# Two weight units asked for ahead instead of three, in a weight-streaming transformer layer

**Profile.** One profiled execution on the slowest core, in us unless ns is written; L12 is line 12 of the kernel. 1 busy time (PEld: TensorE's weight loads), 2 busy tenths in 40 slices (PEclk: granted clock), 3 DMA queues, 4 the chain that ended last, 5 costly groups with the idle time before them and its releaser, 6 DMA issues.

```text
span 849.8 us, 7205 instructions; the slowest of 8 cores (844.2 to 849.8 us)
## 1 busy us (share of the span) xinstructions
PE 692.9 (82%) x2612; PEld 432.1 (51%) x2612; DVE 564.1 (66%) x487; ACT 320.3 (38%) x335; POOL 5.1 (1%) x18
## 2 busy tenths in 40 slices
PE   6977986996798999698787777677878787887876
PEld 2733332376757784123555554444556554555554
DVE  3667767666477683318869776776666866666675
ACT  2440011041311210003265445345556666556563
POOL 1000000000000000000000000000000000000000
PEclk9868889899998999999698897798999999999999
DMA  9999999999999999999999999999999999999997
GB/s 277 333 338 338 334 334 337 333 317 329 329 334 328 331 334 330 329 333 336 331 336 335 338 330 335 338 334 336 337 331 336 340 336 338 338 335 336 334 336 244
DMA packets 39257, 280.54 MB, mean 330 GB/s; under 512 B 4403, under 2 KB 4787, under 8 KB 5302
## 3 DMA queue, kind: packets, MB, share of 16 engines
q1 hardware_dynamic: 38832, 279.72, 98.9%
q10 hardware_dynamic: 390, 0.36, 0.2%
HBM read 279.54 MB, written 0.52 MB: 330 GB/s over the span
## 4 chain that ended last, share of the span: by engine, by line
DMA 72%; PE 16%; DVE 8%; issue 2%; ACT 2%; SPq 1%; ACTq 0%; DVEq 0%
DMA raw<-w_up 26%; DMA raw<-w_ada 20%; DMA raw<-w_dn 16%; DVE acc L696 5%; DMA raw<-w_ckv 4%; DMA raw<-w_uk 2%; PE ps L1013 2%; PE ps L1098 2%; PE ps L1039 2%; DVE split L890 1%; PE ps L996 1%; PE ps L1134 1%; DMA raw<-w_uv 1%; DMA raw<-w_wo 1%; PE ps L1157 1%
## 5 line engine op out<-in xcount | busy, mean ns | idle before, releaser
L890 DVE TENSOR_TENSOR split<-raw,split 128x2048 fp32r<-128x2048 f32 x111 | 253.8, 2291 | 118.1 <-ACT split L554 117.9
L554 ACT ACTIVATE split<-raw 128x2048 fp32r<-128x2048 f32 x111 | 211.8, 1912 | 168.0 <-DMA raw<-w_up 104.9
L696 DVE SCALAR_TENSOR_TENSOR acc<-raw,c,acc 128x1024 f32<-128x1024 f32 x169 | 216.9, 1283 | 65.8 <-DMA raw<-w_ada 60.0
L1216 PE MATMUL ps<-split,small 128*128 128x512 f32 x256 | 104.8, 409 | 38.1 <-DVE split L890 37.9
L1216 PE MATMUL ps<-split,h_parts 128*128 128x512 f32 x192 | 89.2, 464 | 54.7 <-DVE split L890 50.9
L1217 PE MATMUL ps<-split,small 128*128 128x512 f32 x256 | 100.3, 392 | 0.0
L1216 PEld LDWEIGHTS ps<-split,h_parts 128*128 128x128 f32 x192 | 42.0, 219 | 86.7 <-issue 43.5
L1217 PE MATMUL ps<-split,h_parts 128*128 128x512 f32 x192 | 84.3, 439 | 0.0
L1216 PEld LDWEIGHTS ps<-split,small 128*128 128x128 f32 x256 | 48.3, 189 | 64.9 <-issue 56.5
L1039 PE MATMUL ps<-raw,feat 128*128 128x512 f32 x128 | 65.7, 660 | 0.0
L1234 PE MATMUL ps<-raw,feat 128*64 128x512 f32 x128 | 58.4, 598 | 0.0
(11 more groups left out here) (185 smaller groups left out, 594.1 us busy)
## 6 DMA issues: line engine op xcount, KB each, us to landing
raw<-w_ada SPq DMA_DIRECT2D x95, 1024.0 KB, 9.8
raw<-w_up SPq DMA_DIRECT2D x64, 1024.0 KB, 9.3
raw<-w_dn SPq DMA_DIRECT2D x64, 1024.0 KB, 9.3
raw<-w_wo SPq DMA_DIRECT2D x16, 1024.0 KB, 9.5
raw<-w_uq SPq DMA_DIRECT2D x6, 1024.0 KB, 9.3
feat<-xt SPq DMA_DIRECT2D x4, 1024.0 KB, 11.2
raw<-w_cq SPq DMA_DIRECT2D x4, 1024.0 KB, 33.5
raw<-w_ckv SPq DMA_DIRECT2D x4, 1024.0 KB, 33.9
```

The source lines that it names most:

```text
L554: A(parts_of(x)[0], src, ACT.Copy).then_inc(hi_done, 1)
L696: op_ = V.scalar_tensor_tensor(out=to, in0=src[:, k], scalar=c_set[:, row:row + 1], in1=to, op0=ALU.mult, op1=ALU.add)
L890: V.tensor_tensor(low, src, high.bitcast(F32), ALU.subtract).then_inc(lo_done, 1)
L1216: M(o, st, low[:, cols], start=first, stop=False)
```

**Old kernel.**

| | before |
|---|---|
| time, median of 3 runs | 838.51 us (838.51 to 847.69) |
| profiled execution | span 849.8 us on the slowest core, 844.2 to 849.8 us over the cores |
| TensorE (PE) busy | 692.9 us, 82% |
| VectorE (DVE) busy | 564.1 us, 66% |
| ScalarE (ACT) busy | 320.3 us, 38% |
| DMA | 280.54 MB, mean 330 GB/s; the DMA engines 90% busy or more in all 40 slices but the last |
| chain that ended last | DMA 72%, PE 16%, DVE 8% |

**Computes.**

```python
shift, scale, gate = jnp.split(c_act @ w_ada + b_ada, 3, axis=-1)
h = rmsnorm(x, g_pre) * (1 + scale[:, None, :]) + shift[:, None, :]
x = x + gate[:, None, :] * rmsnorm(fn(h), g_post)
# fn of the first sub-layer: mla_mixer
down = h @ w_down                                     # 2048 -> 512 + 512 + 64
q  = rmsnorm(cq, q_norm) @ w_uq                       # "query up"
kv = rmsnorm(ckv, kv_norm) @ w_ukv
out = chunk_causal_attention(q, k, v) @ w_o
# fn of the second sub-layer: squared_relu_mlp, 2048 -> 8192 -> 2048
jnp.square(jax.nn.relu(h @ w_up)) @ w_down
```

**Modification.** One constant is changed.

```diff
 RAW = 14
 SPLIT = 3
 LATE = 4
-FLYING = 3
+FLYING = 2
```

**Effect.** Slower: a run takes 7.7% more time than it did.

The kernel became slower: 903.52 us in the median of 4 runs (901.51 to 907.38) against 838.86 us before, a ratio of 1.077 with a 95% interval of 1.073 to 1.081. That is 65 us more. The profiled executions stand at spans of 900.7 us and 849.8 us; the latter is one of the longer executions of the kernel before, so the two traces show 51 of the 65 us.

What follows compares the result with a forecast made beforehand. The prediction took the weight stream to bound the stage; 216 asks at 0.04 us each add 9 us to 838.5 us, giving 847 us, between 837 and 876 us in 8 cases of 10.

Steps and rivals of the forecast that it cites:

- What bounds the kernel: In the stage in question: the weight stream, at DMA share 1.00 and 335 and 336 GB/s; compute engines follow and add nothing.
- 216 asks: Weight-unit asks from roughly 187 to 843 us: the change takes one unit of backlog away from about 216 of them.
- the cost per unit: Over the touched asks of the weight stream: 0.04 us per unit on average, 216 x 0.04 = 9 us.
- a slack of 1.1 us: Weight stream with two units asked for: what 6.24 us leaves over a lone unit's 5.1 us; under load almost nothing.
- two services: Issue to landing of a weight unit with two asked for: 2 x 3.12 = 6.24 us if the stream stays full.
- a lone unit: Time one weight unit needs alone, estimated as 2.0 us fixed + 3.12 us service = 5.1 us.
- strongest way to the other side: Weight stream: engines run dry every unit, service grows 0.15 us, 32 us in all, 871 us; slower by over 2%, chance 0.41.
- the uneven engines: Weight stream: the 16 DMA engines land their shares at different moments, so a fast one runs dry sooner; no separate size.
- a fixed part near 3 us under load: A lone unit's fixed time may be nearer 3 us than 2.0 us under load, leaving almost no slack.
- the drain of the queue at the end: Last units with no new asks behind: 303 and 291 GB/s instead of 336, so a short backlog costs something.
- the fixed part of a lone transfer: Taken from a 64 KB store of 2.0 us, nearly all of it fixed; a term of the lone unit's 5.1 us.

**Why the prediction was wrong.**

**What bounds the kernel: right.** The prediction held that the weight stream bounds this stage and that 216 asks are touched (in the trace before they run from 158 to 836 us, where the prediction has 187 to 843 us; the count is right). The stretches between 210 and 820 us all lost 6 to 9% of their rate (331 to 336 GB/s became 303 to 312), VectorE and ScalarE were busy as long as before (564 and 320 us), and the time followed the stream.

**The main cause, and the step that failed: the cost per unit.** With two weight units asked for, some of the 16 DMA engines run dry before the packets of the next ask arrive, in every unit. The prediction took only 0.04 us per unit for this, 9 us in all, from a slack of 1.1 us: 6.24 us for two services less an estimated 5.1 us for a lone unit. Measured were 0.26 us per unit on the traced cores (3.39 us instead of 3.13 us from landing to landing), 216 x 0.26 = 56 us; the trace before is of an execution 11 us longer than the median, and by the medians it is 65 / 216 = 0.30 us. Even its strongest way to the other side, engines that run dry in every unit at 0.15 us each and 871 us in all, had the mechanism but was too cheap.

The slack was reckoned for the transfer as a whole, but it is each of the 16 DMA engines that must not run dry. With three units asked for, the engines' reports on one unit lie 2.4 us apart; with four units 4.6 us, at the same speed of the kernel. An engine that is ahead lives on the unit behind. With two units asked for, the next ask is made only when the slowest engine has reported, and a fast engine then has 3.1 us of work less its lead (here the reports lie 1.3 us apart). New packets come too late for some: from about 0.75 us after an ask engines begin to idle, and 3.25 us after it all are busy again. Per unit the 16 engines idle 1.80 engine-us (one us of one engine), where before the change it was none. The packets' own time grew by 2.39 engine-us. (1.80 + 2.39) / 16 = 0.26 us is the loss.

The idle part, less than half of it, is read directly. The growth of the packets' time is that of some 4 packets per unit of over 1000 ns, where it was 0.4; about three quarters of them start 1.25 to 2.5 us after the ask, when engines stand empty, and 14.6 packets are active just before one of them starts, against 15.7 before any other. That they are the first packets of engines that had run empty is argued from this timing, as the trace does not name the engine of a packet.

**The warning signs were named, and priced too low.** The prediction did name the uneven engines and a fixed part near 3 us under load, and the drain of the queue at the end, 303 and 291 GB/s with no new asks behind. It then priced them, without a sum, at less than a sixth of what they cost (0.04 against 0.26 us). The drain rates are near the 303 to 312 GB/s of the change, but those two rows have a DMA share of 1.07 and 1.03: no engine idles in them, while after the change the share is 0.95 to 0.98. So they are no measure of engines that run dry, and the agreement may be chance.

**The two terms of the slack.** A 64 KB store of this kernel, asked for by SyncE, took 2.0 us, and the prediction took that as the fixed part of a lone transfer. The Trainium skill, "DMA: Bandwidth & Descriptors", section "Anatomy of one DMA — SWDGE (gpsimd) path", gives about 2.0 us of fixed cost for one transfer asked for by GpSimd; the store's time is of that size. The other term, the unequal finish of the engines, the prediction named and gave no size: before the change 2.4 us lie between the first and the last report on a unit. The Trainium skill, same page, section "Why a DMA increments its semaphore by 16 and not by 1", says that the engines of one transfer finish independently; the trace agrees, with these 2.4 us.

**How it was shown.** With the wait four units ahead instead of two the kernel took 839.6 us against 839.2 us before, so three units already fill the engines and the cost is one of too few, not of fewer in general. With at most two units asked for, but in column halves, so that one and a half units are left at a landing, the MLP stage streamed at 331 to 334 GB/s and a share of 0.99 or more, as with three units in halves (330 to 332): the bytes asked for at most were not the limit there. That holds for this stage; as a whole both kernels with halves were slower than the kernel before (884.4 and 873.4 against 838.3 us). With each ask made 0.26 us later, the kernel with three units lost nothing (850.5 against 849.8 us on that chip), and the kernel with two went to 933.8 us, by estimate 19 to 30 us above what the change alone would take there.

**What stays open.** Only a third to a half of that added delay was paid, not nearly all as was expected, so the cost is not simply the lateness times the units. Which engines are ahead, whether always the same, and how their lead adjusts, was not tried. Releasing the ask on the first or the eighth of the 16 reports, which would separate the spread of the engines from the delay of the ask, was not tried either.

**What to carry to other kernels.**

In a stream that is always full, as this one, the number of transfers asked for has a floor: what is left in the queue at a landing must cover the time until a new ask's packets arrive plus the lead of the fastest DMA engine over the slowest. Here that needed more than the 3.1 us of one 1 MB unit, and two units left (6.2 us) were enough with room for another 0.26 us. A wait that names all 16 engines is released by the slowest, so reckon the slack from the fastest; a step above the floor cost nothing here (839.6 against 839.2 us), a step below it 7.7%.

**What the runs showed of the hardware that had not been expected.**

- A transfer of 64 neighbouring partitions took 564 ns per 8 KB packet at a full DMA share, 237 GB/s; 128 partitions took 391 ns and 336 GB/s. The kernel went from 839 us to 1202 us by it with two units asked for, and to 1109 to 1217 us with three.
- Cutting each unit into two column halves (4 KB packets, twice the asks) with three units asked for cost 35 us: 873.4 against 838.3 us. In the MLP stage it cost little (330 to 332 against 335 to 336 GB/s), between 300 and 420 us more (308 against 332 GB/s).
- The spread of the 16 reports on one unit grew with the number of units that may be asked for: 1.3 us with two, 2.4 us with three, 4.6 us with four. A wide spread by itself cost nothing.
